# w_in in four row slabs, bias rows as runs of 960 values, and other places for the pooling sums and the gate and up loads

### What does this kernel compute?

```python
def layer(x, ...):                                   # x: (2048, 1024) and (4, 16, 1024) for each core
    z = rmsnorm(x, g_mix_pre) @ w_in                 # w_in: 1024 x 1280
    q, k, v, u = split(z)                            # 512 | 128 | 128 | 512 columns
    s = q @ k.T / 8 + bias                           # window of 192 keys for each 64-row chunk
    bias = rel_bias_table[bucket(k_pos - q_pos)]     # depends on the distance and the head alone
    a = softmax_with_sink(s, sinks) @ v
    m = (trailing_mean(u, windows 2, 4, 8, 16) - u) @ w_pool * pool_scale
    x = x + rmsnorm(concat(a, m) @ w_out)
    h = rmsnorm(x)
    x = x + rmsnorm((silu(h @ w_gate) * (h @ w_up)) @ w_down)      # 2816 wide
    return x + sigmoid(x @ w_ple_gate) * (p @ w_ple)
```

### Which lines change?

`w_in` comes in four slabs of 256 rows, all issued at the start, instead of two halves of columns. `first_slot(kp)` does for every projection and both V tiles of slot 0 the part of the contraction that slab `kp` allows, accumulating in six PSUM banks. The transposes of x tiles 2 and 3 and the bias matmuls move between these parts. `Hk` is read as one run of 960 values in each partition, and lies in the memory of `wo`; the table's columns are permuted for it. The samples' bias goes into step 0, the sinks ahead of the first slab. The loads of x tiles 2 and 3 no longer wait for the first half of `w_in`. The pooling sums of slot 0 are placed in steps 0, 1 and 2 (one, two, one) instead of steps 1 and 2, and the load of `Vsc` in step 20. Gate and up blocks are loaded each by itself, every three steps from step 5, instead of as a pair in steps 4, 8, 12 and 16.

```diff
-    Hk = sb("Hk", [128, 4, 192], F32)
+    Hk = nc.alloc_sbuf_tensor_at("Hk", [128, 4, 256], F32, offset=wo_at)
...
+            def first_slot(kp):
+
+                pe.wait_ge(ld_wA[kp], 16)
+                for z in ZG[0]:
+                    bank = P.bank(("z", 0, z))
+                    for j, oc in enumerate(z):
+                        wc = (oc if oc < 5 else oc + 1) * 128
+                        for k in (2 * kp, 2 * kp + 1):
+                            m = pe.matmul(PF[bank][:, j * 256:(j + 1) * 256], wA[:, k, wc:wc + 128], hT[0][:, k, 0:256], start=(k == 0 and j == 0),
+                                          stop=(k == 7 and j == len(z) - 1))
+                    if kp == 3:
+                        m.then_inc(full[bank], 1)
+                for t in range(2):
+                    for k in (2 * kp, 2 * kp + 1):
+                        m = pe.matmul(PF[2][:, t * 128:(t + 1) * 128], hT[0][:, k, t * 128:(t + 1) * 128], wA[:, k, 640:768], start=(k == 0 and t == 0),
+                                      stop=(k == 7 and t == 1))
+                if kp == 3:
+                    m.then_inc(full[2], 1)
...
-            for z in z_of(0, 4, 1, 3):
-                proj(0, z)
-
-            pe.wait_ge(ld_j2, 16); pe.wait_ge(ld_hk, 48)
+            take_first_slot()
+            first_slot(0)
+            first_slot(1)
+            norm_transposes("n1", 2, 0)
+            norm_transposes("n1", 3, 1)
+            first_slot(2)
+            pe.wait_ge(ld_j2, 16); pe.wait_ge(ld_hk, 32)
             for pi in (0, 2):
...
+            first_slot(3)
             for n in range(STEPS):
                 i, cc = n // 4, n % 4
                 if n < NITEM:
                     scores(n)
...
-                if n == 0:
-                    norm_transposes("n1", 2, next(ring))
-                    norm_transposes("n1", 3, next(ring))
-                    v_rows(0)
-                    v_rows(1)
-                    for z in z_of(0, 5, 7):
-                        proj(0, z)
...
             for hh in range(2):
-                act.dma_start(out=Hk[hh * 64:(hh + 1) * 64, :, :], in_=bass.AP(tensor=rb_dram.tensor, offset=hh * 256, ap=[[1, 64], [512, 4], [1, 192]])).then_inc(ld_hk, 16)
...
+                act.dma_start(out=Hk[hh * 64:(hh + 1) * 64, :, :].rearrange("q j t -> q (j t)")[:, 0:960], in_=bass.AP(tensor=rb_dram.tensor, offset=hh * 1024, ap=[[1, 64], [1, 960]])).then_inc(ld_hk, 16)
...
-            pool.dma_start(out=wA[:, :, 0:640], in_=w_in_v[:, :, 0:640]).then_inc(ld_wA[0], 16)
+            for kp in range(4):
+                pool.dma_start(out=wA[:, 2 * kp:2 * kp + 2, :], in_=w_in_v[:, 2 * kp:2 * kp + 2, :]).then_inc(ld_wA[kp], 16)
             pool.wait_ge(g_half, 1)
-            for t in range(2):
-                rstd("n1", t)
-            pool.wait_ge(ld_wA[0], 16)
-            pool.wait_ge(ld_hk, 48)
-            pool.dma_start(out=wA[:, :, 640:1280], in_=w_in_v[:, :, 640:1280]).then_inc(ld_wA[1], 16)
-            for t in range(2, 4):
+            for t in range(4):
                 rstd("n1", t)
...
-                part = cc - 1 if i == 0 else cc
-                if i < 8 and part in (0, 1):
+                if n < 3:
+                    for k in ((0,), (1, 2), (3,))[n]:
+                        window_sum((0, 0), k)
+                elif i < 8 and cc in (0, 1):
                     for w in WINDOWS[i]:
-                        for k in ((0, 1), (2, 3))[part]:
+                        for k in ((0, 1), (2, 3))[cc]:
                             window_sum(w, k)
-                if n in (4, 8, 12, 16):
-                    load_gate_up(n // 4 - 1)
+                if n in (5, 11, 17, 23):
+                    load_gate((n - 5) // 6)
+                if n in (8, 14, 20, 26):
+                    load_up((n - 8) // 6)
...
-            sp.wait_ge(ld_wA[0], 16)
             xn_load(2)
             xn_load(3)
-            sp.wait_ge(ld_wA[1], 16)
+            sp.wait_ge(ld_wA[3], 16)
             xn_load(4)
```

More of the change, by code:

```diff
@@ L51, in _consts @@
         j2[p, 0, p - p % 64 + 63 - p % 64] = 1.0
-        j2[p, 1, p - p % 16 + 15 - p % 16] = 1.0
+        j2[p, 1, 16 * (2 * (p // 16 % 4) + p // 64) + 15 - p % 16] = 1.0
     sel = np.zeros((10, 128), np.float32)
@@ L180, in build_program @@
     xr = [xr0, sb("xr1", [128, 1024], F32)]
+    wo_at = place["at"]
     wo = sb("wo", [128, 8, 1024], BF16)
@@ L360, in build_program @@
         ld_sink = sem("ld_sink"); ld_tab = sem("ld_tab"); ld_j2 = sem("ld_j2")
-        st_rb = sem("st_rb"); ld_hk = sem("ld_hk")
-        ld_wA = [sem("ld_wA%d" % i) for i in range(2)]
+        st_rb = sem("st_rb"); ld_hk = sem("ld_hk"); ld_hks = sem("ld_hks")
+        ld_wA = [sem("ld_wA%d" % i) for i in range(4)]
         ld_wpl = sem("ld_wpl"); ld_wo = sem("ld_wo"); ld_wpg = sem("ld_wpg"); ld_wpe = sem("ld_wpe")
@@ L375, in build_program @@
         ld_x2T = sem("ld_x2T"); ld_pT = [sem("ld_pT%d" % i) for i in range(2)]; ld_ck = sem("ld_ck"); ld_vsc = sem("ld_vsc"); ld_vsn = sem("ld_vsn"); ld_spx = sem("ld_spx"); st_kv = sem("st_kv")
-        d_ident = sem("d_ident"); d_gcol = sem("d_gcol"); d_wpl = sem("d_wpl"); d_clear = sem("d_clear"); d_rsb = sem("d_rsb"); d_bias = sem("d_bias")
+        d_ident = sem("d_ident"); d_gcol = sem("d_gcol"); d_wpl = sem("d_wpl"); d_clear = sem("d_clear"); d_rsb = sem("d_rsb"); d_bias = sem("d_bias"); d_snk = sem("d_snk")
         d_zero = sem("d_zero"); g_init = sem("g_init"); g_half = sem("g_half"); g_snk = sem("g_snk")
@@ L432, in proj @@
                 pe.wait_ge(d_hT["n1"], 17 if s == 7 else 2 * s + 2)
-                if s == 0:
-                    pe.wait_ge(ld_wA[0 if z[0] < 5 else 1], 16)
                 for j, oc in enumerate(z):
@@ L439, in proj, with take_first_slot @@
                 m.then_inc(full[bank], 1)
+            def take_first_slot():
+                for z in ZG[0]:
+                    bank = next(ring)
+                    done = (a_qk, N_qk[0, z[-1] if z != (1, 2) else 1, 0]) if z[0] < 5 else (d_u, N_u[0, z[0], 0])
+                    for sm, v in P.take(("z", 0, z), bank, done):
+                        pe.wait_ge(sm, v)
+                P.take(("v", 0), 2, (a_v, 2))
+                P.place["v", 1] = P.place["v", 0]
+                pe.wait_ge(d_hT["n1"], 2)
+            def first_slot(kp):
+                pe.wait_ge(ld_wA[kp], 16)
+                for z in ZG[0]:
+                    bank = P.bank(("z", 0, z))
[12 more added lines that the diff above has]
+                    m.then_inc(full[2], 1)
             def v_rows(t):
@@ L444, in v_rows @@
                     pe.wait_ge(s, v)
-                if t == 0:
-                    pe.wait_ge(ld_wA[1], 16)
                 a, b_ = slot_cols(t)
@@ L695, in tensor, with norm_weights @@
             pe.matmul(PF[bank][0:8, 0:256], tb32[0:32, :], oh[0:32, :], start=True, stop=True).then_inc(full[bank], 1)
-            for j, i in enumerate((0, 2)):
+            def norm_weights(j, i):
                 bank = next(ring)
@@ L700, in tensor @@
                 pe.matmul(PF[bank][:, 0:8], gtmp2[j][0:8, :], identf[0:8, 0:8], start=True, stop=True).then_inc(full[bank], 1)
+            norm_weights(0, 0)
             pe.wait_ge(d_ident, 1)
@@ L703, in tensor @@
             norm_transposes("n1", 1, next(ring))
-            for z in z_of(0, 4, 1, 3):
-                proj(0, z)
-            pe.wait_ge(ld_j2, 16); pe.wait_ge(ld_hk, 48)
+            norm_weights(1, 2)
+            bank = next(ring)
+            P.take(("sinks",), bank, (d_snk, 2))
+            pe.wait_ge(ld_sink, 48)
+            pe.matmul(PF[bank][:, 0:5], sel[0:10, :], snk[0:10, 0:5], start=True, stop=True).then_inc(full[bank], 1)
+            take_first_slot()
[5 more added lines that the diff above has]
+            pe.wait_ge(ld_j2, 16); pe.wait_ge(ld_hk, 32)
             for pi in (0, 2):
-                bank = next(ring)
+                bank = pi // 2
                 for s, v in P.take(("bias", pi), bank, (d_bias, pi // 2 + 1)):
                     pe.wait_ge(s, v)
[L712 to L718, removed]
+                pe.matmul(PF[bank][:, 0:384], j2[:, 0, :], Hk[:, pi:pi + 2, 0:192], start=True, stop=True).then_inc(full[bank], 1)
+            first_slot(3)
             for n in range(STEPS):
@@ L722, in tensor @@
                     scores(n)
+                if n == 0:
+                    bank = next(ring)
+                    for sm, v in P.take(("hks",), bank, (d_bias, 3)):
+                        pe.wait_ge(sm, v)
+                    pe.wait_ge(ld_hks, 16)
+                    pe.matmul(PF[bank][:, 0:144], j2[:, 1, :], Hks[:], start=True, stop=True).then_inc(full[bank], 1)
                 if 0 <= n - LAG - 1 < NITEM:
                     p_times_v(n - LAG - 1)
-                if n == 0:
-                    norm_transposes("n1", 2, next(ring))
-                    norm_transposes("n1", 3, next(ring))
-                    v_rows(0)
-                    v_rows(1)
-                    for z in z_of(0, 5, 7):
```

(76 more changed lines are left out.)

### What does the profiler show before the change?

One profiled execution on the slowest core, in us unless ns is written; L12 is line 12 of the kernel. 1 busy time (PEld: TensorE's weight loads), 2 busy tenths in 40 slices (PEclk: granted clock), 3 DMA queues, 4 the chain that ended last, 5 costly groups with the idle time before them and its releaser, 6 DMA issues.

```text
span 816.6 us, 12922 instructions; the slowest of 8 cores (807.3 to 816.6 us)
## 1 busy us (share of the span) xinstructions
PE 766.3 (94%) x4972; PEld 462.1 (57%) x5020; DVE 343.6 (42%) x750; ACT 288.2 (35%) x736; POOL 211.7 (26%) x278
## 2 busy tenths in 40 slices
PE   2789999899899999999999999999999999999997
PEld 1567777565555554555545555455554775466643
DVE  3383777776765431513224223322323333332125
ACT  1374778677552231223312222122311232222133
POOL 1274777556631122300320003200120003200010
PEclk9787999999999999999999999999999999999999
DMA  8999699944259798922440223202340035222001
GB/s 158 179 211 200 126 215 234 199 136 146 100 125 192 170 163 199 172 49 81 126 108 16 71 71 105 68 17 71 80 124 0 18 97 127 46 64 56 1 2 64
DMA packets 71182, 89.54 MB, mean 110 GB/s; under 512 B 36488, under 2 KB 52746, under 8 KB 71121
## 3 DMA queue, kind: packets, MB, share of 16 engines
q0 software_dynamic: 22800, 32.02, 24.9%
q1 hardware_dynamic: 47313, 56.04, 23.4%
q10 hardware_dynamic: 1008, 0.65, 0.4%
HBM read 89.01 MB, written 17.66 MB: 131 GB/s over the span
## 4 chain that ended last, share of the span: by engine, by line
PE 67%; DMA 2%; DVE 2%; issue 1%; POOL 1%; ACT 1%; SPq 0%; ACTq 0%; DVEq 0%; POOLq 0%
PE PS L612 19%; PE PS L589 17%; PE PS L596 17%; PE PS L687 6%; PE PS L571 2%; PE PS L677 1%; DMA pT<-pbf 1%; DMA y_p<-xn 1%; DMA xn<-sc_x 1%; POOL hb L1476 0%; DVE PS L1293 0%; ACT sig_x L980 0%; PE PS L661 0%; DVE xn L1297 0%; PE PS L532 0%
## 5 line engine op out<-in xcount | busy, mean ns | idle before, releaser
L589 PE MATMUL PS<-hT,wg 128*128 128x384 bf16 (+2 forms) x1056 | 179.2, 313 | 3.0 <-ACT sg L914 2.4
L596 PE MATMUL PS<-hT,wu 128*128 128x384 bf16 (+2 forms) x1056 | 179.1, 313 | 0.8 <-DVE actT L1247 0.8
L589 PEld LDWEIGHTS PS<-hT,wg 128*128 128x128 bf16 x1056 | 102.2, 98 | 60.5 <-ACT sg L914 3.2
L596 PEld LDWEIGHTS PS<-hT,wu 128*128 128x128 bf16 x1056 | 103.2, 98 | 55.2 <-DVE actT L1247 1.0
L1247 DVE TENSOR_TENSOR actT<-PS,sg 128x384 bf16<-128x384 f32 (+2 forms) x116 | 60.2, 519 | 153.8 <-PE PS L596 142.6
L914 ACT ACTIVATE sg<-PS 128x384 f32<-128x384 f32 (+2 forms) x116 | 53.1, 458 | 147.4 <-PE PS L589 116.6
L438 PE MATMUL PS<-hT,wA 128*128 128x256 bf16 (+1 forms) x576 | 77.7, 293 | 3.8 <-DMA wA<-w_in 3.8
L1420 POOL TENSOR_SCALAR stats<-stats 128x1 f32<-128x1 f32 (+1 forms) x50 | 12.5, 251 | 241.8 <-ACT hb L820 104.6
L1464 POOL TENSOR_TENSOR Pn<-Sb,stats 128x768 bf16<-128x768 f32 (+3 forms) x36 | 47.3, 1315 | 83.6 <-DVE stats L1206 77.9
L438 PEld LDWEIGHTS PS<-hT,wA 128*128 128x128 bf16 x576 | 59.1, 104 | 15.7 <-issue 4.2
L892 ACT ACTIVATE Sb<-Sb,stats 128x193 f32<-128x193 f32 (+3 forms) x132 | 57.6, 444 | 21.6 <-DVE stats L1192 20.6
(11 more groups left out here) (170 smaller groups left out, 944.7 us busy)
## 6 DMA issues: line engine op xcount, KB each, us to landing
xn<-x_p SPq DMA_DIRECT2D x16, 512.0 KB, 7.0
xr<-x_p SPq DMA_DIRECT2D x16, 512.0 KB, 6.0
sc_x<-xr SPq DMA_DIRECT2D x16, 512.0 KB, 7.4
xn<-sc_x SPq DMA_DIRECT2D x16, 512.0 KB, 4.0
xn<-sc_x POOLq DMA_DIRECT2D x11, 512.0 KB, 4.6
y_p<-xn SPq DMA_DIRECT2D x11, 512.0 KB, 2.6
wg<-w_gate POOLq DMA_DIRECT2D x4, 1024.0 KB, 17.6
wu<-w_up POOLq DMA_DIRECT2D x4, 1024.0 KB, 23.8
```

The costliest lines, as they stand in the source:

```text
L589: m = pe.matmul(PF[gbank][:, 0:n], wg[blk][:, k, cc:cc + 128], hT2[:, k, 0:n], start=(k == 0), stop=(k == 7))
L596: m = pe.matmul(PF[ubank][:, 0:n], wu[blk][:, k, cc:cc + 128], hT2[:, k, 0:n], start=(k == 0), stop=(k == 7))
```

### How fast was the old version?

| what | value |
|---|---|
| time, median of 3 runs | 836.11 us (820.6 to 921.57) |
| time of the profiled execution | 818.43 us |
| its span, slowest core | 816.6 us (cores 807.3 to 816.6) |
| TensorE matmuls busy | 766.3 us, 94% of the span |
| VectorE, ScalarE, GpSimd busy | 42%, 35%, 26% |
| mean granted TensorE clock | 0.984 on the slowest core |
| DMA moved | 89.54 MB, mean 110 GB/s |

### What was predicted before the run?

TensorE is busy for 94% of the span, so its idling before the steady stages was taken as nearly all that can be won. 818.4 - 5.5 - 0.5 - 1 = 811.4 us; with small losses 812 us, range 803 to 824.

### Faster or slower?

The edit cost 0.66% of the run time.

The changed kernel takes 823.89 us (median of 7 runs), beside 820.6 us for the kernel before (7 runs). The ratio is 1.0066, with a 95% interval of 1.0033 to 1.0098: some 5 us slower. All ratios compare fast runs alone, without those in which the cores of one die ran at a lower clock, so they differ a little from the quotient of the medians. The profiled execution has a span of 821.0 us on its slowest core, core 4, which is also the core of the page before.

What follows compares the result with a forecast made beforehand.

Steps and rivals of the forecast that it cites:

- 5.5 us at the start: At the start, loading w_in in four row slabs issued together closes TensorE's wait between column halves: 5.5 us less.
- 0.5 us for the pooling sums: In the first steps, pooling sums spread over three items let the normalisations through sooner: 0.5 us less.
- 1 us for the gate and up loads: In stretches such as 140 to 160 us, single half blocks leave the x transfers more room: 1 us less.
- small losses: Cost of the additional accumulation order, which brings the sum of 811.4 us to 812 us.
- The last of the four slabs: At the start, the last w_in slab lands at 31.9 us, or 30 if the queues never run dry.
- 22 matmuls of 3 to 4 us: At the start, 22 matmuls remain behind the last w_in slab, taking 3 to 4 us at the lowered clock.
- The scores of items 0 and 1: After the start, item 0's scores begin at about 34.5 us and item 1's at about 36, instead of 41.35.
- The clock behind the start: In the first steps, the low clock (0.62 from 35 to 41.3 us, 0.67 from 60 to 70) recurs, shifted.
- VectorE sets the pace of the first steps: Behind item 0's chain, VectorE sets the pace of the first steps; no separate size given.
- The way to the other side: At the start, contending loads land the last slab at 38 us or later; TensorE idles longer, clock stays low: about 825 us.

### Why was the prediction wrong?

**What was forecast:** 812 us (803 to 824), as 818.4 less 5.5 us at the start, 0.5 us for the pooling sums, and 1 us for the gate and up loads, with 0.6 us of small losses. Measured: 823.89 us, 1.0066 (1.0033 to 1.0098) of the kernel before. The time lies inside the stated range, but on the other side of the kernel before.

**The main cause of the outcome:** the new schedule of the gate and up loads puts two blocks of weights, of 1 MB in bfloat16 (2 MB in float32), issued in steps 23 and 26 of the first loop, among the reloads of x1, the residual stream that ScalarE squares for the second norm. ScalarE and behind it TensorE wait for these reloads. With the old loads put back and everything else of the change kept, the kernel took 814.78 us, 0.9951 of the kernel before (0.9928 to 0.9975); with those two blocks not loaded it took 813.52 us, 0.9944; with the new loads alone put into the kernel before it took 829.68 us, 1.0137 (1.0090 to 1.0183). By these ratios the loads cost 9 to 11 us, and the rest of the change earns 4.

**The step that failed** is the term of 1 us gained, that "gate and up loads in single half blocks leave the x transfers more room"; it measured a loss of 9 to 11 us. It looked at the stretch of 140 to 160 us, where DMA was full, and there it was right: TensorE's busy time on core 4 rose from 16.21 to 18.11 us, and a wait of 3.6 us behind a load of x was gone. It did not ask where the loads went. Of the first four pairs of blocks the last was issued at step 16, at 138 us; now its up block is issued at step 26, at 193 us, and in between, at 173 us, the reloads begin. In the kernel before the DMA engines looked idle there (share 0.38 from 180 to 200 us), but what little was moved was waited for: a store and a reload of x1 took 4.3 and 5.2 us to land before, and 9.1 and 11.6 us with the gate block beside them. ScalarE waited 10.3 us for reloads on core 4 instead of 2.0. With the same single blocks loaded every two steps, so that the last is issued at about 140 us, the kernel took 813.75 us, 0.9942 (0.9921 to 0.9963): the gaps between loads were harmless, their end was not.

The Trainium skill, "DMA: Bandwidth & Descriptors", section "Queues, rings and completion order", says that each DMA engine goes round between the queues that have work, a packet at a time. By that rule a block issued just ahead of a reload does not have to finish first, but slows it as long as both run; this trace agrees with it: the gate block, issued 3.2 us ahead, landed at 186.1 us, the reload at 184.9, after 11.6 us instead of 5.2.

**The start came as forecast at item 1, but not all of it was kept.** The last of the four slabs of `w_in` was forecast to land at 30 to 31.9 us: it landed at 31.09, and its matmuls began at 31.85. Behind it 22 matmuls of 3 to 4 us were forecast; there were 18, and they took 2.13 us. The scores of items 0 and 1 were put at 34.5 and 36 us; they came at 34.13 and 35.13. So the lead at item 1 was 6.2 us, where 5.5 were forecast. But 5.5 us were taken off the whole time, and at the scores of item 4 only 2.8 us of the lead were left (53.32 before, 50.52 after, core 4). In those three items TensorE waited 2.5 us for ScalarE's normalised rows, and from 45 to 50 us the granted clock was 0.74 where it had been 1.00. With the old loads and everything else of the change the kernel is 4.0 us quicker than the one before (2.0 to 5.9), where the start and the pooling sums less the small losses were forecast at 5.4.

**The pooling sums' 0.5 us** were not run alone. They are part of the 4.0 us, and whether they help stays open. So does why the lead fell by item 4 and grew again by item 8.

**The clock behind the start** was forecast to be low again, shifted. It was: from 35 to 41.3 us it was 0.62 before and 0.99 after, from 45 to 50 us 1.00 and 0.74, and from 60 to 70 us 0.67 and 0.66. That VectorE sets the pace of the first steps fits the kernel after from 45 to 55 us, where it was busy for 9.2 of 10 us. That the new stalls would bring the clock down once more, to 0.83 from 180 to 200 us, was not foreseen; a group of 16 matmuls behind the first stall took 4.21 us where it takes 2.34.

**The way to the other side** that was named, a last slab that lands at 38 us or later, did not happen. The loss came some 140 us further on, out of the part of the change that had been forecast as a gain of 1 us.

### What carries over to other kernels?

When a transfer is moved, look at both ends of the move: not only at the crowded stretch that it leaves, but at who waits for a transfer in the stretch that it enters. A low DMA share doesn't mean that there is room; here the transfers in it were short and on the path, and one bulk load beside them doubled their time. Loads that are not needed soon belong ahead of such a stretch: the up block issued at 192.85 us was first used after 282 us, and issued by 140 us it cost nothing. And a wait in an engine's program blocks all that stands behind it: ScalarE's 5.64 us for one late reload became 6.01 us of waiting for TensorE and 5.01 for GpSimd.

### What did the runs show of the hardware that was not expected?

A reload of 512 KB beside a weight load of 1 MB that converts float32 to bfloat16 (2 MB read) took 11.6 us from issue to landing, 5.2 without it; a store, 9.1 and 4.3. On core 4 the two collisions added 8.9 us to ScalarE's waits for reloads but moved the same item's scores by 13.7 us, from 219.60 to 233.30: behind the stalls the granted clock fell (0.50 from 186 to 190 us), and the same matmuls took 4.7 us more. With the old loads the same ScalarE waits are 1.1 to 3.2 us, and in the changed kernel 5.4 to 10.5 us, by core.
